# Expert weights loaded with rows in natural order over the partitions, two pieces of 4 KB for one of 8 KB

## The edit

`add_rows` takes 256 consecutive rows for a panel and puts row `128 k + p` of them on partition p. For each partition these are two rows of 4 KB that lie 512 KB apart in HBM; the 128 partitions together read two contiguous stretches of 512 KB. The DMA's output is viewed as `p k n`, so that the same bytes of the slot are filled as before, with other rows. With rows in natural order the tokens and the products need no permutation: the four views lose their `rearrange`, and the copies, the Silu and the products write runs of 512 elements.

The instructions of PE, VectorE, ACT, GpSimd and SP stand in the same order and number as before; only the shapes of the 192 loads (128x2048 to 128x2x1024), of the 16 copies on L2292 and L2293, the 16 Silus on L2526 and the 16 products on L2587 (128x64x8 to 128x512) are other ones. Semaphores, slots and waits are untouched.

```diff
     def add_rows(self, w, i, slot=None, n_slot=None):
-        src = w.rearrange("(p k) n -> p (k n)", p=P)[:, i * ROWS * D:(i + 1) * ROWS * D]
+        src = w[i * ROWS * P:(i + 1) * ROWS * P, :].rearrange("(k p) n -> p k n", p=P)
...
-                    sp.dma_start(self.slots[s], src).then_inc(self.full[s], 16)
+                    sp.dma_start(self.slots[s].rearrange("p (k n) -> p k n", k=ROWS), src).then_inc(self.full[s], 16)
...
-        by_row = lambda x, i: x[:, i // 2].rearrange("t (k m q) -> t m q k", k=KD, m=KD)[:, 4 * (i % 2):4 * (i % 2) + 4]
-        from_turn = lambda i: bank[i % 4].rearrange("t (m q k) -> t m q k", m=4, k=KD)
+        by_row = lambda x, i: x[:, i // 2, i % 2 * 512:(i % 2 + 1) * 512]
+        from_turn = lambda i: bank[i % 4]
...
-        by_row = lambda q, h: buf(q).rearrange("t (k p) -> t p k", k=KD)[:, h * 64:(h + 1) * 64]
-        from_acc = lambda kind, h: acc[kind][h][:].rearrange("t (p k) -> t p k", k=KD)
+        by_row = lambda q, h: buf(q)[:, cols(h)]
+        from_acc = lambda kind, h: acc[kind][h][:]
```

## What the kernel has to compute

```python
cap = max(1, EC_CAPACITY * T // N_EXPERTS)              # 64 tokens for each expert
affinity = jax.nn.softmax((h @ w_router).astype(jnp.float32), axis=-1)
gate_vals, tok_idx = lax.top_k(jnp.swapaxes(affinity, 1, 2), cap)
xs = jax.vmap(lambda hb, ib: hb[ib])(h, tok_idx)
hid = jax.nn.silu(jnp.einsum('becd,edf->becf', xs, w_gate)) * jnp.einsum('becd,edf->becf', xs, w_up)
ye = jnp.einsum('becf,efd->becd', hid, w_down) * gate_vals[..., None].astype(h.dtype)
return jax.vmap(lambda yb, ib: jnp.zeros((T, D), yb.dtype).at[ib.reshape(-1)].add(yb.reshape(-1, D)))(ye, tok_idx)
```

## Where the time went without the edit

| | |
|---|---|
| three runs, us | 2989.16, 2988.18, 2980.58 (median 2988.18) |
| profiled execution, us | 2992.34, its span 2990.5 |
| share of the span that engines are busy | PE 92%, VectorE 38%, ACT 30%, GpSimd 27% |
| moved by DMA | 397.32 MB, 171456 packets, mean 133 GB/s |
| first load of an expert panel issued | 867.5 us |
| first expert matmul on the PE | 954.0 us |
| first matmul of `scatter` | 1421.2 us |

### Profiler output for the unedited kernel

The page is one execution under the profiler, slowest core; times in us unless marked ns, Lnnn a source line. Parts: engine busy times, 40 slices in busy tenths (PEclk is TensorE's granted clock), DMA queues, the critical chain, the costliest instruction groups (busy, mean ns, idle before and its releaser), DMA issues. The chain is left out here.

```text
span 2990.5 us, 56040 instructions
## 1 busy us (share of the span) xinstructions
PE 2749.9 (92%) x25331; PEld 2143.8 (72%) x25331; DVE 1133.4 (38%) x1530; ACT 912.0 (30%) x1444; POOL 799.2 (27%) x228
## 2 busy tenths in 40 slices
PE   6988988888896999878899999998999999999999
PEld 4866877777774343323699989986888878878887
DVE  3424775766344111102554556363211123421111
ACT  3123232432324000000454555543322232232222
POOL 3321331231211000000332332222434434434443
PEclk8999999999997999999999999998999999999999
DMA  7211201013043999999223221321222223323331
GB/s 258 64 32 28 83 18 62 7 59 104 4 187 118 395 426 426 427 427 419 99 71 85 71 71 57 86 81 60 84 92 93 98 85 99 99 85 99 99 99 57
DMA packets 171456, 397.32 MB, mean 133 GB/s; under 512 B 9519, under 2 KB 99604, under 8 KB 145876
## 3 DMA queue, kind: packets, MB, share of 16 engines
q1 hardware_dynamic: 170240, 390.34, 35.8%
q10 hardware_dynamic: 980, 3.40, 0.3%
HBM read 387.36 MB, written 4.19 MB: 131 GB/s over the span
## 5 line engine op out<-in xcount | busy, mean ns | idle before, releaser
L186 POOL TENSOR_TENSOR weight_ring_lo<-weight_ring,weight_hi 128x2048 fp32r<-128x2048 f32 (+1 forms) x144 | 656.6, 4560 | 1807.2 <-ACT weight_hi L175 1767.1
L175 ACT CAST weight_hi<-weight_ring 128x2048 fp32r<-128x2048 f32 (+1 forms) x144 | 271.2, 1885 | 579.9 <-PE late L233 310.8
L233 PE MATMUL late<-weight_hi,latT_hi 128*128 128x512 f32 x572 | 175.4, 429 | 0.0
L214 PE MATMUL late<-latT_lo,weight_hi 128*128 128x512 f32 x680 | 168.0, 389 | 0.0
L214 PE MATMUL late<-latT_hi,weight_hi 128*128 128x512 f32 x680 | 168.0, 389 | 0.0
L214 PE MATMUL late<-latT_hi,weight_ring_lo 128*128 128x512 f32 x680 | 168.0, 389 | 0.0
L1958 POOL TENSOR_TENSOR rws_E<-rws_AT,rw_tri 128x768 f32<-128x768 f32 x40 | 83.5, 2112 | 280.6 <-DVE rws_AT L1842 177.6
L233 PE MATMUL late<-weight_ring_lo,latT_hi 128*128 128x512 f32 x572 | 157.1, 397 | 0.0
L233 PE MATMUL late<-weight_hi,latT_lo 128*128 128x512 f32 x572 | 156.5, 396 | 0.0
L214 PEld LDWEIGHTS late<-latT_lo,weight_hi 128*128 128x128 f32 x680 | 127.7, 188 | 26.5
L214 PEld LDWEIGHTS late<-latT_hi,weight_ring_lo 128*128 128x128 f32 x680 | 127.6, 188 | 26.5
(11 more groups left out here) (677 smaller groups left out, 5262.0 us busy)
## 6 DMA issues: line engine op xcount, KB each, us to landing
weight_ring<-in_mlp_w SPq DMA_DIRECT2D x64, 1024.0 KB, 5.1
weight_ring<-in_w_gate SPq DMA_DIRECT2D x41, 1024.0 KB, 14.6
weight_ring<-in_w_down SPq DMA_DIRECT2D x38, 1024.0 KB, 14.7
weight_ring<-in_w_up SPq DMA_DIRECT2D x36, 1024.0 KB, 12.9
weight_ring<-in_a_wqkv SPq DMA_DIRECT2D x36, 1024.0 KB, 5.0
weight_ring<-in_w_mod SPq DMA_DIRECT2D x24, 1024.0 KB, 5.8
weight_hi_spare<-in_w_up SPq DMA_DIRECT2D x16, 1024.0 KB, 13.1
weight_hi_spare<-in_w_down SPq DMA_DIRECT2D x16, 1024.0 KB, 14.6
```

Of the source, the lines that this page charges most:

```text
L175: self.nc.scalar.copy(self.view(self.hi[:, q % 2], p, True), self.view(self.slots[self.slot[p]], p, True)).then_inc(self.hi_ready, 1)
L186: self.nc.gpsimd.tensor_tensor(self.view(self.lo[:, s], p, True), self.view(self.slots[s], p, True), self.view(self.hi[:, q % 2], p, True) ...
L214: last = nc.tensor.matmul(dst, left(a, k), right(b, k), start=(a + b + k == 0), stop=(a == 1 and k == KD - 1))
L233: last = nc.tensor.matmul(dst, left(a, HK * r + k), right(b, k), start=(r + a + b + k == 0), stop=(r == 1 and a == 1 and k == HK - 1))
```

## Measured

Change in run time: +0.32%.

The changed kernel takes 2996.14 us (median of seven runs, 2991.90 to 3004.06) against 2988.18 us (seven runs, 2980.58 to 2992.90). The ratio on record is 1.0032 with a 95% interval of 1.0018 to 1.0046 (the quotient of the two medians is 1.0027). The kernel became slower by 4 to 8 us, at the edge of what can be told from no change.

What follows compares the result with a forecast made beforehand. Panel transfers were taken to bound the expert stage from 1021 to 1393 us. Packets add 6.4 us, all other terms nothing: 2988.2 + 6.4 = 2994.6 us, with 2983 to 3007 us for 8 in 10.

Steps and rivals of the forecast that it cites:

- What bounds the stage: Expert stage: the PE sets the pace from 967 to 1021 us, panel transfers at 427 GB/s from 1021 to 1393.
- The price of a packet: Saturated panel loads: 128 packets more at 0.33 ns cost 0.042 us a panel, 6.4 us over 151 panels; 50%.
- The slower rival: Panel loads: a 4 KB piece is as slow as a 2 KB piece, 19.2 us more, 3007.4 us; chance 20%.
- Hidden: Panel loads: the second piece of a partition is free or slots leave slack, no change, 2988.2 us; chance 17%.
- Contiguous reads: First 54 us of expert loads: natural order gives back up to 7.1 us, 2987.5 us with the pieces' price; 13%.
- Token copies at nothing: Router: ACT's 16 copies may finish 7.7 us earlier, but VectorE's chain sets the Relu, so no gain.
- Silu and products at nothing: Expert stage: 16 x 0.49 us on ACT and 16 x 0.4 us on VectorE may go, without gain.

Runs made afterwards that it cites:

- second trace: The kernel before, unchanged, traced once more as a single execution: 466.9 us from the first expert matmul to `scatter`.
- the later ones: The changed kernel again, 12 runs on one chip with 29 of the kernel before: 2991.03 against 2986.89 us, ratio 1.0014.

## Review

### Why the prediction came out as it did

The forecast was 2994.6 us, 6.4 us more, with 63% for within 0.3%. By the medians it came within, 0.27% and 0.14%, though the first ratio on record, 1.0032, lies just beyond. Point by point:

- **What bounds the stage.** Right. The transfers set the pace from 1021 us on, and the price of smaller pieces arrives in full: 5.4 us to the last chunk of down 6 with 4 KB, 17.7 us to `scatter` with 2 KB.
- **The price of a packet.** Right in mechanism, a little large in size: 0.33 ns a packet and panel forecast, 0.30 and 0.29 measured, so 151 x 0.038 = 5.7 us for the forecast's 6.4. It was read from the elapsed time of neighbours at 2 and 8 KB, of which the 10 us with 2 KB gave 406 GB/s and 100 us of the stage give 408; the recorded durations, which gave 11.0, count overlapping time twice (102.3% of the stretch for 4 KB).
- **The slower rival** (4 KB as slow as 2 KB): out, 420 GB/s against 408. The Trainium skill, DMA: Bandwidth & Descriptors, section on the iDMA fabric, has 408.7 GB/s for rows of 4 KiB; the traces here do not agree, with 420 GB/s for pieces of 4 KB and 408 for 2 KB.
- **Hidden:** out, since the rate fell to 420 GB/s and the stage grew longer.
- **Contiguous reads:** out. The 371 GB/s of the earlier trace rows, on which this rival rested, depends on where the stretch is cut. The kernel before moves 382 there in its second trace, whose stage began 3.6 us earlier, and the changed kernel 381. Cut from 13 to 67 us behind the first expert matmul, the stretch has 371 and 371 GB/s in the kernel before and 369 in all three traces of the changed one. And pieces in old and natural order move the same 42.04 MB.
- **Token copies at nothing:** wrong, by 1.1 to 1.4 us. That VectorE's chain of eight rounds sets the Relu was right: ACT waits for it. The step that failed is the next one, that GpSimd's last subtraction is "done at 939.26, 4 us before" the gather and so counts for nothing. The chain behind the Relu held a scan of 3.10 us beside that subtraction, and I took its length for its own. Shorter copies let GpSimd finish earlier and took 1.9 us out of it; 0.45 us went back (about 0.8 against the second trace before), since the gather ran longer at 1.2 GHz: the granted clock was 0.50 for its first 5 us, before for its first 4.
- **Silu and products at nothing:** right. ACT's idle time ahead of the Silus stayed (161.2 us for 16), and the version with short Silus and 8 KB pieces has the 467.2 us of before.
- **Not in the sum:** the clock at the turn to down 7, 1.7 us in the first trace.

By the first trace: 5.4 + 1.6 - 1.4 = 5.6 us up to `scatter`. The medians say 8.0 in the first runs (interval of the ratio 5 to 14) and 4.1 in the later ones (1 to 8). That the total came so near to 6.4 is in part luck: the two terms that the sum left out, 1.6 us of clock and 1.4 us of router, nearly cancel.

### What to carry to other kernels

When a stage runs at the full rate of the DMA engines, count its packets: the time of a panel grew by the same 0.30 ns with each packet at 2, 4 and 8 KB, and such a price is best read from the elapsed time of two saturated stretches with other packet sizes, not from the packets' durations. Before accepting a permutation that keeps pieces long, or giving up the long pieces to be rid of it, try the other walk through the same elements: runs in SBUF and steps in PSUM gave the short copies here without any loss of transfer rate. And where one instruction takes several times as long as others of its size, look for an instruction of another engine that runs beside it and ends shortly before it does.

### What the runs showed of the hardware that I had not expected

Two of VectorE's instructions with two SBUF inputs, the scan and the product behind it (L2342), took turns with GpSimd's subtraction. A scan of 16x512 takes 1.21 us alone and 3.10 when GpSimd's began 0.32 us earlier; it then ended 1.08 us after GpSimd, so nearly 2 of the 3.10 us that the profile counts as busy look like waiting. When the scan was first, by 0.14 us, GpSimd took 3.21 us in place of 2.34 and VectorE's next instruction 2.65 in place of 0.68. MAX8 and MATCH_REPLACE8, with one input of 16x512, kept 0.68 and 0.66 us beside the same GpSimd instruction. The Trainium skill, SBUF — State Buffer, section "Who interferes with whom", says this much: with both inputs in SBUF a VectorE instruction contends with GpSimd's reads, and the second to issue is blocked until the first ends. The traces here agree.

On ACT a copy of 128x512 from PSUM took 1.07 us with 512-byte steps in its SBUF output and 0.66 us with runs of 64 elements, with 32-byte steps in its PSUM input. On VectorE the product of gate and up, which reads one input from SBUF through the same view, took 1.10 and 0.74 us.
